# First feed-forward layer's down projection by seven block products in its two middle groups too

**Profile.** The page is one execution under the profiler, slowest core; times in us unless marked ns, Lnnn a source line. Parts: engine busy times, 40 slices in busy tenths (PEclk is TensorE's granted clock), DMA queues, the critical chain, the costliest instruction groups (busy, mean ns, idle before and its releaser), DMA issues.

```text
span 1721.1 us, 28599 instructions; the slowest of 8 cores (1718.8 to 1721.1 us)
## 1 busy us (share of the span) xinstructions
PE 1664.6 (97%) x8428; PEld 781.5 (45%) x8428; DVE 1126.2 (65%) x2013; ACT 597.5 (35%) x1069; POOL 671.8 (39%) x836
## 2 busy tenths in 40 slices
PE   5898999999999999999999999999999999999998
PEld 2443455544444444454444444444454444444443
DVE  4655667576665656576666666666776757768658
ACT  4357786321403304322222222223342133332334
POOL 3313566500000000367677677777882002304002
PEclk9999999999999999999999999999999999999999
DMA  9722022241313302343214225125113122221304
GB/s 229 124 43 41 14 34 42 39 76 25 56 25 68 58 16 38 52 67 59 39 30 86 36 30 87 33 31 86 21 39 53 25 50 50 38 50 26 62 1 196
DMA packets 67284, 93.50 MB, mean 54 GB/s; under 512 B 46400, under 2 KB 46656, under 8 KB 67136
## 3 DMA queue, kind: packets, MB, share of 16 engines
q0 software_dynamic: 16704, 60.82, 21.6%
q1 hardware_dynamic: 50144, 30.76, 7.2%
q10 hardware_dynamic: 288, 0.10, 0.0%
HBM read 133.60 MB, written 8.39 MB: 82 GB/s over the span
## 4 chain that ended last, share of the span: by engine, by line
PE 90%; DVE 4%; issue 3%; ACT 1%; POOL 1%; DMA 1%; DVEq 0%; POOLq 0%; ACTq 0%; SPq 0%
PE pm L933 53%; PE pm L943 27%; PE pm L1154 4%; PE pm L1218 1%; PE pm L1213 1%; PE pm L938 1%; DVE h L1411 1%; PE pm L1209 1%; DMA h<-x 1%; ACT junk L1256 0%; DVE hnT L1443 0%; PE pm L1200 0%; DVE arena L1757 0%; DVE arena L1481 0%; DVE arena L1431 0%
## 5 line engine op out<-in xcount | busy, mean ns | idle before, releaser
L933 PE MATMUL pm<-wring,arena 128*128 128x512 bf16 (+1 forms) x1792 | 413.7, 379 | 0.2 <-issue 0.2
L1411 DVE TENSOR_TENSOR h<-pm,h 128x512 f32<-128x512 f32 x416 | 282.9, 687 | 167.9 <-PE pm L933 159.6
L933 PE MATMUL pm<-hnT,wring 128*128 128x512 bf16 (+1 forms) x1408 | 325.4, 384 | 10.9 <-DVE hnT L1443 7.9
L1773 POOL DMA_DIRECT2D wring<-wtiles x116 | 64.6, 563 | 643.4 <-PE pm L943 411.5
L933 PE MATMUL pm<-wring,hnT 128*128 128x512 bf16 x1280 | 299.9, 379 | 0.0
L933 PEld LDWEIGHTS pm<-wring,arena 128*128 128x128 bf16 (+1 forms) x1792 | 174.3, 98 | 206.8 <-issue 1.0
L943 PE MATMUL pm<-hnT,wring 128*128 128x512 f16 x960 | 235.9, 379 | 3.6 <-DVE pm L1613 1.3
L933 PEld LDWEIGHTS pm<-hnT,wring 128*128 128x128 bf16 (+1 forms) x1408 | 137.8, 99 | 175.5 <-issue 20.9
L933 PEld LDWEIGHTS pm<-wring,hnT 128*128 128x128 bf16 x1280 | 122.0, 98 | 132.9
L1613 DVE TENSOR_TENSOR pm<-pm,arena 128x512 f32<-128x512 f32 x80 | 55.9, 699 | 147.2 <-PE pm L943 147.2
L943 PEld LDWEIGHTS pm<-hnT,wring 128*128 128x128 f16 x960 | 93.1, 98 | 119.5 <-issue 9.8
(11 more groups left out here) (155 smaller groups left out, 2192.0 us busy)
## 6 DMA issues: line engine op xcount, KB each, us to landing
wring<-wtiles POOLq DMA_DIRECT2D x116, 512.0 KB, 7.7
h<-x SPq DMA_DIRECT2D x16, 512.0 KB, 10.0
out<-arena SPq DMA_DIRECT2D x16, 512.0 KB, 2.7
arena<-arena SPq DMA_TRANSPOSE x80, 2.4
xn<-positions SPq DMA_DIRECT2D x4, 256.0 KB, 3.6
arena<-ret_norm_w SPq DMA_DIRECT2D x4, 256.0 KB, 7.8
wring<-norm_final_w SPq DMA_DIRECT2D x1, 512.0 KB, 10.3
smask<-c_smask SPq DMA_DIRECT2D x1, 256.0 KB, 14.5
```

What stands on the lines that cost most here:

```text
L933: mm = eng.matmul(out, lhsT=lhs[i], rhs=rhs[i], start=i == 0, stop=i == n - 1)
L1411: bk.release(eng.tensor_tensor(out=hs, in0=bk.of(*use)[:, :], in1=hs, op=ALU.add), *use)
L1773: w_in[slot(tag)].mark(eng.dma_start(out=to, in_=dr["wtiles"][issued]), by=16)
```

**Old kernel.**

- median of 3 runs: 1723.42 us
- the profiled execution's own time: 1722.87 us
- its span, slowest core (all cores 1718.8 to 1721.1 us): 1721.1 us
- TensorE busy: 1664.6 us (97% of the span)
- VectorE busy: 1126.2 us (65%)
- GpSimd busy: 671.8 us (39%)
- ScalarE busy: 597.5 us (35%)
- chain that ended last, TensorE's share: 90%
- granted TensorE clock, all cores: 0.994 to 0.996

**Task.**

```python
D_MODEL = 1024; SEQ = 2048; FFN_HIDDEN = 2816
for layer in range(2):
    h = h + mixer(layer, rmsnorm(h, norm_mix_w[layer]))     # conv + HGRN2, then retention with rotary q/k
    hn = rmsnorm(h, norm_ffn_w[layer])
    gate, up = jnp.split(hn @ ffn_w_in[layer], 2, axis=-1)
    h = h + (jax.nn.silu(gate) * up) @ ffn_w_out[layer]     # the down projection: 2816 x 1024
return rmsnorm(h, norm_final_w)

def rotary(x, pos):
    ang = pos.astype(jnp.float32)[..., None] * inv_freq
    cos, sin = jnp.cos(ang)[:, :, None, :], jnp.sin(ang)[:, :, None, :]
    ...
```

**Patch.**

- Layer 0's groups 1 and 2 get the seven-product down projection as well: per group 8 pairs of 21 matmuls in place of 16 tiles of 12 times 2. The plain "down" steps of these groups go.
- Room for its sums: s1 and s2 of each block stand in the halves of the cosine and sine tables that the rope steps fill later, s4 of all blocks in one place of ring slot 5 (so its sum waits for the products of the block before), the weight sums in the rest of these places, in the mask tiles and a rest of the arena. The ring of layer 0's feed-forward part has 7 slots in place of 8.
- The rope steps of a column block are 14 in place of 18 (two conversions and one range test with its add are left out), and they are given out at one per product unit in groups 0 to 2 and three in group 3, in place of two in all. The second half of the tables waits for the last pair of group 2.
- In both layers GpSimd's sums of activations wait until VectorE has made its four of the group, and the order of the four later blocks' sums is 0, 2, 1, 3 in place of 0, 1, 2, 3.
- The group 0 down projection of layer 0 takes the same turn of PSUM banks as that of layer 1.

```diff
-ROPE = 18
+ROPE = 14
-DOWN7 = {1: (1, 2)}
+DOWN7 = {0: (1, 2), 1: (1, 2)}
+DOWN_SLOT = 5
...
-    inner = [6, 7, 8, 9, 2, 3, 4, 5]
-    start = (last - first) % 8
-    outer = SUM_SLOTS + inner[start:] + inner[:start]
+    inner = [6, 7, 8, 9, 2, 3, 4]
+    start = (last - first) % 7
+    outer = [DOWN_SLOT] + SUM_SLOTS + inner[start:] + inner[:start]
...
-            s = inner[(i - first) % 8]
+            s = inner[(i - first) % 7]
...
                 if l == 0:
-                    for _ in range(2):
+                    for _ in range(1 if gi < 3 else 3):
                         yield ("rope", count["rope"])
                         count["rope"] += 1
...
                 if p % 2 == 0:
-                    yield from down_sums(l, gi, b + 1, (0, 1, 2, 3))
+                    yield from down_sums(l, gi, b + 1, (0, 2, 1, 3))
...
+    late = [x[:, 1024:2048].bitcast(BF16) for x in (cosT, sinT)]
+    s4 = sums_of_three(DOWN_SLOT, 0)
+    sd[0] = [[x[:, o:o + 768].bitcast(PROD).rearrange("p (c s) -> p c s", c=3) for o in (0, 768)] + [s4] for x in late]
+    pieces = [x[:, 1536:2048] for x in late] + [ring[:, DOWN_SLOT, o:o + 512] for o in (768, 1280)]
+    pieces += [smask[:].bitcast(BF16)[:, o:o + 512] for o in (0, 512)] + [junk[:, o:o + 512] for o in (0, 512)] + [rest]
+    td[0] = [[pieces[3 * k + li].bitcast(PROD) for li in range(3)] for k in range(3)]
...
-        if b >= 2:
+        if l == 0 and k == 3 and b > 0:
+            engine.wait_ge(*bk.filled("d3", (l, gi, pr - 1)))
+        elif b >= 2:
             engine.wait_ge(*bk.filled("d3", (l, gi, pr - 3)))
...
-            turn = (6, 7, 4, 0, 1, 2, 3, 5) if (l, gi) == (1, 0) else (3, 5, 4, 0, 1, 2)
+            turn = (6, 7, 4, 0, 1, 2, 3, 5) if gi == 0 else (3, 5, 4, 0, 1, 2)
...
-            elif s[0] == "rope" and s[1] < 4 * ROPE and s[1] % ROPE in (11, 17):
+            elif s[0] == "rope" and s[1] < 4 * ROPE and s[1] % ROPE in (9, 13):
                 n = s[1]
                 cb = n // ROPE
                 act.wait_ge(rope_dve, rope_dve.at(n - 1))
-                to = (sinT if n % ROPE == 11 else cosT)[:, cb * 512:(cb + 1) * 512]
+                if cb >= 2:
+                    act.wait_ge(*bk.filled("d4", last_pair[0]))
+                to = (sinT if n % ROPE == 9 else cosT)[:, cb * 512:(cb + 1) * 512]
...
                 if k == 1:
-                    op = eng.tensor_copy(out=tA, in_=pos_i)
+                    op = eng.tensor_scalar(out=tA, in0=pos_i, scalar1=invf, scalar2=None, op0=ALU.mult)
                 elif k == 2:
-                    op = eng.tensor_scalar(out=tA, in0=tA, scalar1=invf, scalar2=None, op0=ALU.mult)
-                elif k == 3:
                     op = eng.tensor_scalar(out=pos_i, in0=tA, scalar1=1.0 / TWO_PI, scalar2=None, op0=ALU.mult)
-                elif k == 4:
-                    op = eng.tensor_copy(out=co, in_=pos_i)
-                elif k == 5:
-                    op = eng.scalar_tensor_tensor(out=tA, in0=co, scalar=-CW1, in1=tA, op0=ALU.mult, op1=ALU.add)
-                elif k == 6:
-                    op = eng.scalar_tensor_tensor(out=tA, in0=co, scalar=-CW2, in1=tA, op0=ALU.mult, op1=ALU.add)
-                elif k == 12:
+                elif k in (3, 4):
+                    op = eng.scalar_tensor_tensor(out=tA, in0=pos_i, scalar=-CW1 if k == 3 else -CW2, in1=tA, op0=ALU.mult, op1=ALU.add)
+                elif k == 10:
...
             elif s[0] == "dsum" and s[3] > 0:
+                pool.wait_ge(*dsum_done(s[1], s[2], 0, 3))
                 dsum_pool.mark(token_sums(eng, pool, *s[1:]), *s[1:])
...
+        sp.wait_ge(*bk.filled("d4", last_pair[0]))
         rmask_in.mark(eng.dma_start(out=smask[:], in_=dr["c_rmask"]), by=16)
```

More of the change, by code:

```diff
@@ L119, in weight_slots @@
             held[s] = "sums"
+        elif i >= last and s == DOWN_SLOT and held[s] not in tags[last:]:
+            held[s] = "down sums"
         turns[s] = turns.get(s, 0) + 1
@@ L464, in behind_last @@
             yield ("p4" if prev[0] == "quad" else "d4", prev[1])
+        if l == 0 and prev and prev[0] == "pair" and prev[1][1:] == (DOWN7[l][-1], T // 2 - 1):
+            yield ("used", ["down sums"])
     def down_sums(l, gi, b, which):
@@ L718, in emit @@
     p5s[0] = AR.f(GS)
-    assert AR.off <= AR.top
+    rest = AR.b(GS)
     AR.reset(after_rest)
@@ L729, in emit @@
     free_slots, free_tags = down_slots()
+    tags_before = {0: [("eo", 3)], 1: free_tags}
     def sums_of_three(slot, o):
         return ring[:, slot, o:o + 768].bitcast(PROD).rearrange("p (c s) -> p c s", c=3)
-    sd = [[sums_of_three(free_slots[2 * b + k // 2], 768 * (k % 2)) for k in range(2)] for b in range(2)]
+    sd, td = {}, {}
+    sd[1] = [[sums_of_three(free_slots[2 * b + k // 2], 768 * (k % 2)) for k in range(2)] for b in range(2)]
     for b in range(2):
-        sd[b].append(sums_of_three(free_slots[2 * b + 1], 0))
+        sd[1][b].append(sums_of_three(free_slots[2 * b + 1], 0))
     pieces = [ring[:, free_slots[2 * b], 1536:2048] for b in range(2)]
@@ L739, in emit @@
     pieces += [smask[:].bitcast(BF16)[:, o:o + 512] for o in (0, 512)] + [junk[:, 0:512]]
-    td = [[pieces[3 * k + li].bitcast(PROD) for li in range(3)] for k in range(3)]
+    td[1] = [[pieces[3 * k + li].bitcast(PROD) for li in range(3)] for k in range(3)]
+    late = [x[:, 1024:2048].bitcast(BF16) for x in (cosT, sinT)]
[4 more added lines that the diff above has]
+    td[0] = [[pieces[3 * k + li].bitcast(PROD) for li in range(3)] for k in range(3)]
     AR.reset()
@@ L812, in dsum_done, with down_sum @@
         return (dsum_pool if b else dsum_dve), (dsum_pool if b else dsum_dve).at(l, gi, b, k)
-    def down_sum(p, k, li):
-        return sd[p // 2 % 2][k][:, li, (p % 2) * 128:(p % 2 + 1) * 128]
+    def down_sum(l, p, k, li):
+        return sd[l][p // 2 % 2][k][:, li, (p % 2) * 128:(p % 2 + 1) * 128]
     def hn_of(l):
@@ L878, in token_sums @@
         a21, a22 = at[:, 0:2 * nl:2, odd], at[:, 1:2 * nl:2, odd]
-        s1, s2, s4 = (x[:, 0:nl, :] for x in sd[b % 2])
+        s1, s2, s4 = (x[:, 0:nl, :] for x in sd[l][b % 2])
         for j in range(2 * nl):
@@ L882, in token_sums @@
                 engine.wait_ge(*up_ready(l, gi, j, 2 * (pr // 4) + half))
-        if b >= 2:
+        if l == 0 and k == 3 and b > 0:
+            engine.wait_ge(*bk.filled("d3", (l, gi, pr - 1)))
+        elif b >= 2:
             engine.wait_ge(*bk.filled("d3", (l, gi, pr - 3)))
         elif gi > DOWN7[l][0]:
-            engine.wait_ge(*bk.filled("d3", (l, gi - 1, T // 2 - 3 + 2 * b)))
+            engine.wait_ge(*bk.filled("d3", (l, gi - 1, T // 2 - 1 if l == 0 and k == 3 else T // 2 - 3 + 2 * b)))
         else:
-            for tag in free_tags:
+            for tag in tags_before[l]:
                 engine.wait_ge(*bk.filled(*w_done[tag]))
@@ L1126, in tensor_program @@
                     pe.wait_ge(*dsum_done(l, gi, pr // 2, 3))
-                    lhs = [down_sum(pr, 2, li) for li in range(len(grp))]
+                    lhs = [down_sum(l, pr, 2, li) for li in range(len(grp))]
                     rhs = [down_quarter(l, jp, 1, 1) for jp in grp]
@@ L1134, in tensor_program @@
                     lhs = [at[:, 2 * li + 1, odd] for li in range(len(grp))]
-                    rhs = td[2]
+                    rhs = td[l][2]
                 elif s[0] == "d5":
@@ L1138, in tensor_program @@
                     pe.wait_ge(dweight_ok, dweight_ok.at(l, gi, len(grp) - 1, 0))
-                    lhs = [down_sum(pr, 0, li) for li in range(len(grp))]
-                    rhs = td[0]
+                    lhs = [down_sum(l, pr, 0, li) for li in range(len(grp))]
+                    rhs = td[l][0]
                 elif s[0] == "d6":
@@ L1144, in tensor_program @@
                     pe.wait_ge(dweight_ok, dweight_ok.at(l, gi, len(grp) - 1, 2))
-                    lhs = [down_sum(pr, 1, li) for li in range(len(grp))]
-                    rhs = td[1]
+                    lhs = [down_sum(l, pr, 1, li) for li in range(len(grp))]
+                    rhs = td[l][1]
                 else:
@@ L1159, in tensor_program @@
                         w_done[("ffo", l, jp)] = s
+                if s == ("d4", last_pair[0]):
+                    w_done["down sums"] = s
             elif s[0] == "down":
@@ L1625, in vector_program @@
                 else:
-                    for tag in free_tags:
+                    for tag in tags_before[l]:
                         dve.wait_ge(*bk.filled(*w_done[tag]))
-                    dve.wait_ge(mean_sq, mean_sq.at(F1, T - 1))
+                    dve.wait_ge(mean_sq, mean_sq.at(F0 if l == 0 else F1, T - 1))
                 if k == 0:
-                    to, ops = td[0][li], (down_quarter(l, jp, 0, 1), down_quarter(l, jp, 0, 0))
+                    to, ops = td[l][0][li], (down_quarter(l, jp, 0, 1), down_quarter(l, jp, 0, 0))
                 elif k == 1:
@@ L1635, in vector_program @@
                     dve.wait_ge(dweight_ok, dweight_ok.at(l, gi, li, 0))
```

(25 more changed lines are left out.)

**Outcome.** New time over old: 0.9898, so faster.

The changed kernel takes 1705.1 us, the one before 1722.9 us (its profiled execution; the median of its twelve runs beside the experiments is the same): a ratio of 0.9898 with a 95% interval of 0.9884 to 0.9912, 17.8 us less.

A forecast was written before the change was run, and what follows sets the result against it. TensorE was taken to bound the kernel where the change acts. The terms summed as 1723.4 - 10.3 + 2.5 - 2.5 + 1.0 = 1714.1 us; the forecast was given as 1714.3 us, range 1709.5 to 1721.

The forecast's parts named there:

- 48 matmuls less, 10.3 us: Layer 0's groups 1 and 2: 24 matmuls fewer each, 48 x 0.2156 = 10.3 us off the path if the sums stay hidden.
- term 4: Layer 0's group 3: three rope steps a unit fit; round trips to ScalarE's sines and the positions' load cost 1 us.
- Idle time in layer 1, 2.5 of 5.0 us given back: Layer 1's pairs: GpSimd kept out until VectorE's four sums are made; about half of TensorE's 5.0 us idle time goes, 2.5 us.
- The same idle time new in layer 0's pairs, 2.5 us: Layer 0's new pairs: TensorE idles 2.5 us, as first products still wait for the first sum; cancels layer 1's gain.

**Why the time fell by 17.8 us where 9.1 us were forecast.**

The forecast's direction was right, its size was not: the range of 1709.5 to 1721 us began 4.4 us above the measured 1705.1. The main cause of what was measured is twofold: 48 matmuls fewer on the engine that bounds the time (10.4 us), and one wait that lets GpSimd start its sums of a group only when VectorE's four are made, which took 5 us of TensorE's idle time out of layer 1 and kept 4 us of it out of layer 0. The forecast's terms one by one (they add up to 1714.1 us; it was given as 1714.3):

1. **48 matmuls less, 10.3 us: right.** TensorE bounds this part; in 80 us without idle time it starts 371 matmuls, one per 0.2156 us, so 48 are worth 10.3 us. By the starts of the matmuls layer 0's middle groups are 10.4 us shorter. With only these pairs put back to the plain form, the rest of the change kept, the same stretches are 11.2 us longer; the 0.8 us more stand in group 3's products (76.68 us against 75.85 before), where that kernel waits longer for VectorE (term 4).

2. **Idle time in layer 1, 2.5 of 5.0 us given back: mis-sized; this step failed.** Nearly all of it came back. The down stage of group 1 went from 34.89 to 31.90 us and that of group 2 from 33.84 to 31.84 us; 147 matmuls at 0.2156 us are 31.7 us. The cause is GpSimd's wait: added by itself to the kernel before, it takes 5.4 us off the whole kernel (1717.55 us; 5.1 us in these two stages), and taken out of the changed kernel it costs 9.9 us (1715.0 us) over both layers. Another 0.37 us came back ahead of group 1's down stage, and not through GpSimd's wait (see below).

3. **The same idle time new in layer 0's pairs, 2.5 us: mis-sized for the same reason.** Their down stages take 31.90 and 31.88 us, with 0.1 us of idle time in each stretch around them; group 1's products, in which the first sum is awaited, are 0.24 us longer. Without GpSimd's wait they take 33.88 and 33.86 us, so the change would have cost 4.0 us of its gain in layer 0.

4. **Rope steps in group 3, 1.0 us for waits on the sines and the positions' load: the wait came, the sum of the side effects had the other sign.** Group 3's products cost 0.4 us (77.70 against 77.30 us for group 2's of the same length): once in the group VectorE stands for the positions' load, 0.3 to 1.7 us by core, and TensorE then waits 0 to 0.8 us for VectorE. Group 0's products became 0.53 us shorter: TensorE's wait for VectorE before the group's last gate and up product went from 0.76 to 0.22 us, with one rope step a unit for VectorE in place of two. The stretch through the retention became 0.47 us shorter. Both gains are as large in the kernel without layer 0's pairs, so they do not come from the pairs; what gives the second was not tried singly.

The main cause of the miss is thus the idle time, 5.4 of the 8.7 us: 2.9 us more given back in layer 1 (5.4 less 2.5) and 2.5 us not lost in layer 0. The side effects of term 4 are another 2.2 us (1.0 us of cost forecast, 1.2 us of gain measured, 0.2 of it ahead of the feed-forward part, where the two kernels are the same), the distance of the slowest core from the others 0.8 us. The forecast had named the mechanism, that VectorE's sums are slow beside GpSimd's, and then kept half of the idle time "as the first products still wait for the first sum". The trace of before could have priced that. Its waits in layer 1's group 1 and, from 1562 us, in group 2, with the VectorE operations ahead of them:

```profile
1448.45 0.81 PE L1154 MATMUL pm<-wring 128*128 128x512 f16 x3 [0.45 <-DVE wring L893]
...
1449.97 1.39 DVE L895 TENSOR_TENSOR arena<-arena 128x768 f16<-128x768 f16 x1
...
1453.42 0.81 PE L1154 MATMUL pm<-wring 128*128 128x512 f16 x3 [0.72 <-DVE wring L898]
...
1454.62 0.81 PE L1154 MATMUL pm<-wring 128*128 128x512 f16 x3 [0.39 <-DVE h L1653]
...
1562.62 1.99 DVE L898 TENSOR_TENSOR wring<-arena,wring 128x768 f16<-128x768 f16 x1
...
1565.96 0.81 PE L1154 MATMUL pm<-wring 128*128 128x512 f16 x3 [0.39 <-DVE h L1653]
1566.33 1.93 DVE L1618 TENSOR_TENSOR arena<-xn,arena 128x512 f16<-128x512 f32 x1
...
1569.44 0.59 PE L1154 MATMUL pm<-smask,arena 128*128 128x512 f16 x2 [1.38 <-DVE h L1411]
```

Of TensorE's waits in group 1's pairs (0.45, 0.72, 0.39 and 1.55 us, 3.1 us in all) only the first 0.45 us is a wait for the first sum. The other three come behind three VectorE operations that ran beside GpSimd and took 1.39, 1.99 and 2.11 us (two fp16 sums and an odd product, which is gate times up for the second half of a unit's tokens) where they take 0.55, 0.55 and 0.69 us alone: 3.7 us lost by VectorE, more than the 2.7 us that TensorE then waited. In group 2 there is no wait for the first sum at all: its two waits, 0.39 and 1.38 us, stand behind a sum of 1.99 us and an odd product of 1.93 us.

What the rows show of the mechanism: in the changed kernel without GpSimd's wait VectorE's sum of 0.55 us started 0.05 us after one of GpSimd's (1.64 us), took 2.00 us, and ended 0.41 us after it. With it the same sum takes 0.55 us. VectorE's adds that read one operand from PSUM keep their time beside GpSimd (two take 1.27 us in the kernel before while GpSimd's 1.96 us sum runs, and 1.28 us in the changed one where GpSimd starts only near their end). The Trainium skill, "SBUF — State Buffer", section "Who interferes with whom", says: "A DVE instruction with two SBUF inputs contends with a GpSimd instruction that reads SBUF", and that one with at most one SBUF input, outside VectorE's 2-port performance modes, does not. This case's traces agree on both sides, 2.00 against 0.55 us and 1.27 against 1.28 us.

Why the wait costs nothing: GpSimd's first sum now starts at 1439.12 us, 0.9 us after VectorE's fourth, and its four sums of 1.6 to 1.9 us are done before the products that read them. With its four sums in the old order the kernel takes 1705.7 us and all four down stages stay the same within 0.01 us, so there is slack of at least one sum. The order of the sums, which the change also touches, has no part in the gain.

Left open are two small parts. Layer 1's group 1 products are 0.37 us shorter in every variant with the new slots and rope steps, with or without GpSimd's wait, and not in the kernel before with only the wait added. This is the wait for the first sum itself, 0.45 us before: VectorE starts the odd product ahead of that sum 0.37 us earlier, measured from ScalarE's result that it needs.

```profile
1446.84 0.69 DVE L1618 TENSOR_TENSOR arena<-xn,arena 128x512 f16<-128x512 f32 x1 [1.14 <-ACT arena L1369]
...
1434.09 0.69 DVE L1639 TENSOR_TENSOR arena<-xn,arena 128x512 f16<-128x512 f32 x1 [0.77 <-ACT arena L1388]
```

The first line is the kernel before, the second the changed one; why it starts earlier is not shown. The other part is some 0.8 us of the 17.8 that come from which core is the slowest.

**What to carry to other kernels.**

Where two engines share a burst of elementwise work, look at the duration of the same instruction alone and beside the other engine. Here VectorE's sum of 0.55 us became one of 2.0 us beside GpSimd, and letting the engine with slack start after the burst of the critical one gave 5 us for one line and kept another 4 us from being lost. Price an idle time wait by wait, not by half: take from each wait what the slowed instructions ahead of it lost, and keep only the waits that have none (here 0.45 of 5.0 us, an upper bound as it turned out). In a stage that TensorE bounds without idle time, matmuls saved are worth count times interval, here within 0.1 us of 10.3.

**What the runs showed of the hardware that was not expected.**

GpSimd's operations are stretched as well, though less: in the kernel before two of its sums began while one of VectorE's had 0.26 and 0.45 us left to run, and took 1.77 and 1.96 us where they take 1.64 us alone; in the changed kernel one began with 0.41 us of the odd product left and took 1.90 us. And the single place for one of layer 0's sums, which looked like a cost, keeps GpSimd away from VectorE in the changed kernel without GpSimd's wait: GpSimd stood for 5.10 us until a product had freed the place, VectorE's odd product took 0.67 us in that gap against 1.92 us in layer 1, and group 1's down stage lost 2.0 us there against 3.5 in layer 1.
